# Expert biases as two float32r parts over 128 rows, in a fused encoder block with 32 experts

## The chip, the core and the metric

The kernel runs on one core of one Trainium2 chip. The metric is the device time of one execution in microseconds (us). Three executions of the kernel before took 1152.04, 1148.51 and 1156.82 us; the median is 1152.04.

## The reference

One encoder block on 256 tokens of width 1024, all in float32: a latent attention branch and a short convolution branch, both gated and merged, then a mixture of 32 experts of which each token takes 4. The part that matters here is the expert:

```python
hm = xb @ w1[e] + b1[e]                # w1[e] is 1024 x 2048, b1[e] has 2048 numbers
gate, up = hm[:, :D_FF], hm[:, D_FF:]
gate = jnp.minimum(gate, SWIGLU_LIMIT)
up = jnp.clip(up, -SWIGLU_LIMIT, SWIGLU_LIMIT)
glu = gate * jax.nn.sigmoid(SWIGLU_ALPHA * gate)
ys = ((up + 1.0) * glu) @ w2[e] + b2[e]  # w2[e] is 1024 x 1024, b2[e] has 1024 numbers
```

The weights of all experts are 32 x (8 MB + 4 MB), read once from HBM.

## The kernel before, in words

The program is written by hand for each engine, with semaphores between them. The first 160 us hold the attention and convolution branches. Their large products are done as three float32r matmuls over parts of the operands (`in_parts`, L707): ScalarE makes the upper part with a copy that writes float32r (`upper`, L459), VectorE makes the rest as whole minus upper (`lower`, L1084). Then `x1_part` (L859) multiplies by w_o in plain float32, VectorE adds the residual (`x1_add`, L1293), PE transposes (L873), and the router follows (L891 logits, L1310 to L1316 top 4, ranks by L936 to L939). In this stage SyncE (SP) issues, after `y_mm`, the router's weights (L342), the expert biases (L344, L346), and then expert weights.

The experts then run in pairs (`two_experts`, L981 on). Each expert e = 2 pair + a takes up to 64 tokens:

- `gate_up` (L930 on): two bias matmuls (L851) start the PSUM banks GATE and UP, then for eight tiles k of w1 there are four float32 matmuls (L958), on two halves of the array's columns at a time. The buffer of an even expert's w1 is `W1B`, that of an odd one `W1`. The bias matmul takes a selector `sel[a]` (64 rows x 128) as stationary operand and the biases of all experts (64 rows x 512) as moving one. Rows 0 to 31 of the biases hold the first half of each 1024 columns, rows 32 to 63 the second; the selector is one in row e for the first 64 outputs, and in row 32 + e for the others.
- `gather` (L925) picks the tokens of a later expert.
- `expert_y` (L960 on): four transposes (L966), one bias matmul for b2 (L972), a wait for ScalarE's copy of the transposed activations (L627), and eight tiles of w2 with two matmuls each (L978).
- after the second expert of a pair, four matmuls (L1010) give the tokens their sums.

In a pair the order on PE is gate_up(1), gather, expert_y(0), gate_up(0 of the next pair), expert_y(1), combine.

The weights have one buffer for the w1 of even experts (8 MB), one for the w1 of odd experts (8 MB) and one for w2 (4 MB, shared by both). SP issues one transfer per tile as soon as the tile's last reader is done, in one fixed order on one queue. A transfer that waits holds up all behind it. With w1(p,a) and w2(p,a) for pair p and expert a of it, the order around the start is w1(1,0), w1(1,1), w2(0,1), w1(2,0), w2(1,0), w1(2,1), w2(1,1), w2(2,0), and then in a loop w1(j+1,0), w2(j,1), w1(j+1,1), w2(j+1,0) from j = 2. The wait ahead of w1 is in L318 and L319, that ahead of w2 in L324 and L325.

Of the kernel before, what the change touches and what calls it, by code (L numbers as in the profile page):

```python
# [35 lines left out]
CH = 64  # L36
# [11 lines left out]
def build(nc, x, positions, norm1_g, w_in, q_a_norm_g, kv_a_norm_g, w_uq, w_ukv, q_norm_g, k_norm_g,  # L48
# [8 lines left out]
    with ctx:  # L57
# [115 lines left out]
        b1_sb = view(SM, 0, 2, 512, rows=2 * EXPERTS)  # L173
        b2_sb = SM[0:2 * EXPERTS, 1024:1536]
# [3 lines left out]
        sel = [SM[0:2 * EXPERTS, 2304 + P * i:2304 + P * (i + 1)] for i in range(2)]  # L178
        half_mask = SM[0:2 * EXPERTS, 2560:2688]
        rank = view(SM, 2688, TT, EXPERTS + 2)  # L180
        one_hot = SM[0:2 * EXPERTS, 2756:2756 + EXPERTS + 2]
# [47 lines left out]
        router_in, b1_in, b2_in = sem("router_in"), sem("b1_in"), sem("b2_in")  # L229
# [42 lines left out]
        def _(sp):  # L272
# [38 lines left out]
            def load_experts(c):  # L311
# [16 lines left out]
                if isinstance(c, int):  # L328
# [14 lines left out]
                    for i in range(2):  # L343
                        sp.dma_start(b1_sb[i * EXPERTS:(i + 1) * EXPERTS, :, :],  # L344
                                     expert_b1[0].rearrange("e (s h n) -> e s h n", s=2, h=2)[:, :, i, :]).then_inc(b1_in, 16)
                        sp.dma_start(b2_sb[i * EXPERTS:(i + 1) * EXPERTS, :],  # L346
                                     expert_b2[0].rearrange("e (h n) -> e h n", h=2)[:, i, :]).then_inc(b2_in, 16)
# [49 lines left out]
        def _(pool):  # L397
# [42 lines left out]
            for i in range(2):  # L440
                rows_i = slice(i * EXPERTS, (i + 1) * EXPERTS)

                link(pool.memset(half_mask[rows_i, i * CH:(i + 1) * CH], 1.0))
                link(pool.memset(half_mask[rows_i, (1 - i) * CH:(2 - i) * CH], 0.0))
            link(pool.memset(one_hot, 0.0))
            for i in range(2):
                part = one_hot[i * EXPERTS:(i + 1) * EXPERTS, :]
# [8 lines left out]
        def _(act):  # L456
# [141 lines left out]
            for d in range(2, KT):  # L598
                gate_sigmoid(d)
                if d + 1 < KT:  # L600
                    branches_upper(d + 1)
                if d + 2 < KT:
                    gates_upper(d + 2)
            for i in range(2):
# [54 lines left out]
        def _(pe):  # L659
# [189 lines left out]
            def bias(s, a):  # L849

                pe.matmul((GATE, UP)[s][:, :], sel[a], b1_sb[:, s, :], start=True, stop=True)  # L851
# [30 lines left out]
            def logits(t):  # L882
                for k in range(KT):
                    if t == 1 and k == KT // 2:


                        pe.wait_ge(b1_in, 32)
# [73 lines left out]
            def expert_y(pair, a):  # L961
# [10 lines left out]
                pe.matmul(YP[:, :], sel[a], b2_sb, start=True, stop=True)  # L972
# [39 lines left out]
            def experts(c):  # L1012
                pair = c * PAIRS
                if isinstance(c, int):
# [3 lines left out]
                    pe.wait_ge(b2_in, 32)  # L1018
# [20 lines left out]
        def _(dve):  # L1039
# [278 lines left out]
            def first_selectors():  # L1318

                for a in range(2):  # L1320
                    dve.tensor_scalar(sel[a], half_mask, one_hot[:, a:a + 1], None, mult).then_inc(sel_ready, 1)
# [148 lines left out]
```

## Time and profile before

| what | value |
|---|---|
| median of three runs | 1152.04 us |
| lowest, highest | 1148.51, 1156.82 us |
| span of the profiled execution | 1154.1 us |
| PE busy (matmul) | 1111.0 us, 96% |
| mean rate of all transfers | 374 GB/s |
| L851, both w1 biases | 128 records, 64.6 us busy |
| L972, b2 bias | 64 records, 35.9 us busy |

The span is that of the one execution that was profiled; no separate time is given for it, and it lies 2.1 us above the median of the three runs. A float32 matmul stands in the profile as two records, so 64 matmuls of L851 are 128 records. The records of consecutive matmuls overlap: the distance from one start to the next tells what a matmul costs, not its length. Names with `_parts` are the same memory as those without, seen as parts in float32r.

### The profile page before, as it was taken

How to read it: one execution, taken by the hardware profiler on the slowest of the kernel's cores; microseconds unless marked ns; L12 is line 12 of the kernel's file. 1: busy time of each engine (PE TensorE's matmuls, PEld its weight loads, DVE VectorE, ACT ScalarE, POOL GpSimd, SP SyncE). 2: the span in 40 equal slices, each digit the busy share in tenths (PEclk: the TensorE clock that was granted, in tenths of full speed). 3: DMA queues.
4: the chain of work that ended last, by engine and by line, in shares of the span. 5: the costliest groups of instructions: out<-in, count | busy, mean ns of one | idle time of the engine just before them, and what ended most of it. 6: DMA issues, size and time to landing. Idle time of an engine off the chain costs nothing.

```text
span 1154.1 us, 14108 instructions
## 1 busy us (share of the span) xinstructions
PE 1111.0 (96%) x5240; PEld 505.4 (44%) x5240; DVE 313.0 (27%) x644; ACT 138.7 (12%) x242; POOL 14.7 (1%) x46
## 2 busy tenths in 40 slices
PE   8999999999999999999999999999999999999997
PEld 5888986443434343434343434343424243423332
DVE  4675532212121212121212121212212131211212
ACT  2265312000000000000000000000000000000001
POOL 2100000000000000000000000000000000000000
PEclk9999999799999999999999999999999999999999
DMA  9516859699969999999999999999999999999996
GB/s 334 176 40 211 329 197 376 279 418 417 418 268 370 420 418 418 418 418 419 418 418 417 417 417 417 417 418 418 418 418 418 418 417 418 417 418 418 418 417 272
DMA packets 91098, 431.84 MB, mean 374 GB/s; under 512 B 9777, under 2 KB 19042, under 8 KB 58306
## 3 DMA queue, kind: packets, MB, share of 16 engines
q1 hardware_dynamic: 90978, 431.41, 92.5%
q0 software_dynamic: 96, 0.11, 0.2%
q8 instruction: 15, 0.25, 0.1%
q14 instruction: 9, 0.07, 0.0%
HBM read 430.44 MB, written 1.05 MB: 374 GB/s over the span
## 4 chain that ended last, share of the span: by engine, by line
PE 69%; DMA 14%; SPq 12%; DVE 2%; issue 2%; ACT 1%; POOL 0%; ACTq 0%; DVEq 0%
PE bank L958 25%; DMA W<-in_expert_w 14%; PE bank L978 14%; PE bank L707 7%; SPq L325 7%; PE bank L925 5%; SPq L319 4%; PE bank L851 3%; PE bank L1010 3%; PE bank L859 2%; PE bank L972 1%; PE bank L737 1%; PE bank L683 1%; PE bank L748 1%; PE bank L757 1%
## 5 line engine op out<-in xcount | busy, mean ns | idle before, releaser
L978 PE MATMUL bank<-W,W1B 128*64 128x512 f32 x1024 | 227.8, 596 | 9.5 <-ACT W1B L627 9.0
L958 PE MATMUL bank<-W1B,HT 128*64 128x512 f32 x1024 | 227.2, 596 | 7.3 <-DMA W1B<-in_expert_w 7.3
L958 PE MATMUL bank<-W,HT 128*64 128x512 f32 x1024 | 226.3, 598 | 1.5 <-DMA W<-in_expert_w 1.0
L1366 DVE TENSOR_SCALAR HT<-bank 128x512 f32<-128x512 f32 x32 | 22.1, 691 | 472.2 <-PE bank L958 472.2
L978 PEld LDWEIGHTS bank<-W,W1B 128*64 128x64 f32 x1024 | 71.3, 137 | 163.3 <-issue 150.1
L958 PEld LDWEIGHTS bank<-W1B,HT 128*64 128x64 f32 x1024 | 70.8, 137 | 161.2 <-issue 138.8
L958 PEld LDWEIGHTS bank<-W,HT 128*64 128x64 f32 x1024 | 72.0, 138 | 153.8 <-issue 145.3
L622 ACT ACTIVATE YB<-HT 128x512 f32<-128x512 f32 x32 | 20.2, 630 | 600.1 <-DVE HT L1366 600.1
L1010 PE MATMUL bank<-OT,YB 128*128 128x512 f32 x128 | 58.7, 601 | 13.3 <-DVE OT L1385 13.3
L1385 DVE COPY OT<-bank 64x512 f32<-64x512 f32 x32 | 21.9, 683 | 168.7 <-PE bank L978 168.7
L851 PE MATMUL bank<-W1B 64*128 64x512 f32 x128 | 64.6, 624 | 1.6 <-DVE HT L1370 1.6
L925 PEld LDWEIGHTS bank<-W1B,H 128*128 128x128 f32 x480 | 54.7, 192 | 12.2 <-issue 12.2
L925 PE MATMUL bank<-W1B,H 128*128 128x128 f32 x480 | 57.6, 278 | 0.0
L1406 DVE TENSOR_TENSOR X<-bank,X 128x512 f32<-128x512 f32 x64 | 44.3, 692 | 27.8 <-PE bank L1010 27.8
L630 ACT ACTIVATE OT<-bank 64x512 f32<-64x512 f32 x32 | 19.0, 593 | 237.3 <-PE bank L978 237.3
L1010 PEld LDWEIGHTS bank<-OT,YB 128*128 128x128 f32 x128 | 23.0, 189 | 49.9 <-issue 49.9
L707 PE MATMUL bank<-W1B_parts,W_parts 128*128 128x256 f32 x144 | 40.4, 281 | 0.0
L707 PE MATMUL bank<-W1B_parts 128*128 128x256 f32 x144 | 40.3, 280 | 0.0
L851 PEld LDWEIGHTS bank<-W1B 64*128 64x128 f32 x128 | 21.5, 188 | 41.1 <-issue 41.0
L707 PE MATMUL bank<-W_parts 128*128 128x256 f32 x264 | 37.5, 288 | 0.0
L1370 DVE TENSOR_SCALAR HT<-bank 128x512 f32<-128x512 f32 x32 | 22.1, 691 | 54.1 <-PE bank L966 52.6
L972 PE MATMUL bank<-W1B 64*128 64x512 f32 x64 | 35.9, 641 | 0.0
(209 smaller groups left out, 763.4 us busy)
## 6 DMA issues: line engine op xcount, KB each, us to landing
W1B<-in_expert_w SPq DMA_DIRECT2D x128, 1024.0 KB, 18.8
W<-in_expert_w SPq DMA_DIRECT2D x128, 1024.0 KB, 18.8
W<-in_expert_w SPq DMA_DIRECT2D x256, 512.0 KB, 16.8
W<-in_w_in SPq DMA_DIRECT2D x8, 1024.0 KB, 11.6
W<-in_w_in SPq DMA_DIRECT2D x2, 2048.0 KB, 18.0
W<-in_w_o SPq DMA_DIRECT2D x2, 2048.0 KB, 12.5
W1B<-in_w_in SPq DMA_DIRECT2D x1, 2048.0 KB, 24.5
W<-in_w_o_mla SPq DMA_DIRECT2D x1, 2048.0 KB, 7.9
```

What stands on the lines that cost most here:

```text
L319: sp.dma_start(w1_of[a][:, k, :], expert_w1[0, ds(j * 2 + a, 1), k * P:(k + 1) * P, :].rearrange("a p n -> p (a n)")).then_inc(w1_in[a][k] ...
L325: sp.dma_start(w2_sb[:, k, :], expert_w2[0, ds(j * 2 + a, 1), k * P:(k + 1) * P, :].rearrange("a p n -> p (a n)")).then_inc(w2_in[k], 16)
L707: ins = pe.matmul(dst, w[i].bitcast(part32), v[j].bitcast(part32), start=(first and n == 0), stop=(last and n == 2))
L851: pe.matmul((GATE, UP)[s][:, :], sel[a], b1_sb[:, s, :], start=True, stop=True)
L859: last = pe.matmul(bank[4 + 2 * t + i][:, :], mergedT[:, k, t * P:(t + 1) * P], w_o_sb[i][:, k, :], start=(k == 0), stop=(k == KT - 1))
L925: last = pe.matmul(dst, h_sb[:, t, k * P:(k + 1) * P], pick[:, t, :], start=(t == 0), stop=(t == TT - 1))
L958: last = pe.matmul(dst[g * CH:(g + 1) * CH, :], xT[:, k, a * CH:(a + 1) * CH], w1_of[a][:, k, at:at + 512], start=False, stop=True, skip_g ...
L972: pe.matmul(YP[:, :], sel[a], b2_sb, start=True, stop=True)
L978: last = pe.matmul(YP[i * CH:(i + 1) * CH, :], actT[:, q, g * CH:(g + 1) * CH], w2_sb[:, k, 512 * i:512 * i + 512], start=False, stop=True ...
L1010: pe.matmul(dsts[i][:, :], comb[:, t, :], y_sb[:, i, :], start=True, stop=True).then_inc(comb_mm, 1)
L1366: dve.tensor_scalar(gate_sb, GATE[:, :], LIMIT, None, ALU.min).then_inc(gate_ready, 1)
L1406: dve.tensor_tensor(x_sb[:, t, cols], dsts[i][:, :], x_sb[:, t, cols], add).then_inc(added, 1)
```

## The change

The biases are loaded twice, on rows 0 to 63 and on rows 64 to 127 (eight transfers on SP instead of four). ScalarE rounds the upper copy to float32r in place; of the lower copy it writes the rounded values into a spare place (`b_up` in the memory of HT), and VectorE subtracts them, so that rows 64 to 127 hold the rest. The selector and its mask get 128 rows, with the same ones in both halves. Each bias is then added by one matmul in float32r over 128 rows, in place of a float32 matmul over 64 rows. PE's order of matmuls stays; the first bias matmul waits for the two parts instead of the transfer.

```diff
--- before.py
+++ after.py
@@ -170,15 +170,21 @@
         comb = view(YB, 512, TT, P)
         pick_w = view(YB, 768, TT, P)
-        b1_sb = view(SM, 0, 2, 512, rows=2 * EXPERTS)
-        b2_sb = SM[0:2 * EXPERTS, 1024:1536]
+        b_sb = SM[:, 0:1536]
+        b1_sb = view(SM, 0, 2, 512)
+        b2_sb = SM[:, 1024:1536]
+        SM_PARTS = W1B_PARTS[:, KT * 2 * FF:]
+        UPS, LOWS = slice(0, 2 * EXPERTS), slice(2 * EXPERTS, 4 * EXPERTS)
+        b_parts = SM_PARTS[:, 0:1536]
+        b1_parts, b2_parts = view(SM_PARTS, 0, 2, 512), SM_PARTS[:, 1024:1536]
+        b_up = HT_PARTS[:, 0:1536]
-        sel = [SM[0:2 * EXPERTS, 2304 + P * i:2304 + P * (i + 1)] for i in range(2)]
-        half_mask = SM[0:2 * EXPERTS, 2560:2688]
+        sel = [SM_PARTS[:, 2304 + P * i:2304 + P * (i + 1)] for i in range(2)]
+        half_mask = SM[:, 2560:2688]
         rank = view(SM, 2688, TT, EXPERTS + 2)
-        one_hot = SM[0:2 * EXPERTS, 2756:2756 + EXPERTS + 2]
+        one_hot = SM[:, 2756:2756 + EXPERTS + 2]
 
         logit = view(OT, 0, TT, EXPERTS)
         mask = view(OT, 64, TT, EXPERTS)
@@ -226,7 +232,8 @@
         gates_in = [sem(f"gates_in{i}") for i in range(4)]
         mla_in, cnv_in = sem("mla_in"), sem("cnv_in")
         wo_in = [sem(f"wo_in{i}") for i in range(2)]
-        router_in, b1_in, b2_in = sem("router_in"), sem("b1_in"), sem("b2_in")
+        router_in, b_in_up, b_in_low = sem("router_in"), sem("b_in_up"), sem("b_in_low")
+        b_up_ready, b_low_ready = sem("b_up_ready"), sem("b_low_ready")
         w1_in = [[sem(f"w1{'ab'[a]}_in{k}") for k in range(KT)] for a in range(2)]
         w2_in = [sem(f"w2_in{k}") for k in range(KT)]
         stored = [sem(f"stored{n}") for n in range(2 * TT)]
@@ -340,11 +347,12 @@
 
                     sp.wait_ge(y_mm, KT)
                     sp.dma_start(rw_sb, rows(router_w[0])).then_inc(router_in, 16)
-                    for i in range(2):
-                        sp.dma_start(b1_sb[i * EXPERTS:(i + 1) * EXPERTS, :, :],
-                                     expert_b1[0].rearrange("e (s h n) -> e s h n", s=2, h=2)[:, :, i, :]).then_inc(b1_in, 16)
-                        sp.dma_start(b2_sb[i * EXPERTS:(i + 1) * EXPERTS, :],
-                                     expert_b2[0].rearrange("e (h n) -> e h n", h=2)[:, i, :]).then_inc(b2_in, 16)
+                    for g in range(4):
+                        i, rows_g, landed = g % 2, slice(g * EXPERTS, (g + 1) * EXPERTS), b_in_up if g < 2 else b_in_low
+                        sp.dma_start(b1_sb[rows_g, :, :],
+                                     expert_b1[0].rearrange("e (s h n) -> e s h n", s=2, h=2)[:, :, i, :]).then_inc(landed, 16)
+                        sp.dma_start(b2_sb[rows_g, :],
+                                     expert_b2[0].rearrange("e (h n) -> e h n", h=2)[:, i, :]).then_inc(landed, 16)
                     load_w1(0, 0, range(3, KT - 1), free=True)
                     load_w2(0, 0)
 
@@ -437,14 +445,14 @@
 
             pool.wait_ge(o_mm, HEADS)
             link(pool.memset(rank[:, :, EXPERTS:], -1.0))
-            for i in range(2):
-                rows_i = slice(i * EXPERTS, (i + 1) * EXPERTS)
-
-                link(pool.memset(half_mask[rows_i, i * CH:(i + 1) * CH], 1.0))
-                link(pool.memset(half_mask[rows_i, (1 - i) * CH:(2 - i) * CH], 0.0))
+            for g in range(4):
+                i, rows_g = g % 2, slice(g * EXPERTS, (g + 1) * EXPERTS)
+
+                link(pool.memset(half_mask[rows_g, i * CH:(i + 1) * CH], 1.0))
+                link(pool.memset(half_mask[rows_g, (1 - i) * CH:(2 - i) * CH], 0.0))
             link(pool.memset(one_hot, 0.0))
-            for i in range(2):
-                part = one_hot[i * EXPERTS:(i + 1) * EXPERTS, :]
+            for g in range(4):
+                part = one_hot[g * EXPERTS:(g + 1) * EXPERTS, :]
                 link(pool.affine_select(out=part, in_=part, compare_op=ALU.not_equal, fill=1.0,
                                         base=0, pattern=[[-1, EXPERTS + 2]], channel_multiplier=1))
             pool.sem_inc(consts2, 1)
@@ -601,6 +609,11 @@
                     branches_upper(d + 1)
                 if d + 2 < KT:
                     gates_upper(d + 2)
+            act.wait_ge(gate_mm, KT)
+            act.wait_ge(b_in_low, 64)
+            upper(b_up[LOWS, :], b_sb[LOWS, :]).then_inc(b_up_ready, 1)
+            act.wait_ge(b_in_up, 64)
+            upper(b_parts[UPS, :], b_sb[UPS, :]).then_inc(b_up_ready, 1)
             for i in range(2):
                 for t in range(TT):
 
@@ -848,7 +861,7 @@
 
             def bias(s, a):
 
-                pe.matmul((GATE, UP)[s][:, :], sel[a], b1_sb[:, s, :], start=True, stop=True)
+                pe.matmul((GATE, UP)[s][:, :], sel[a].bitcast(part32), b1_parts[:, s, :].bitcast(part32), start=True, stop=True)
 
             def x1_part(t, i, tiles):
 
@@ -884,7 +897,8 @@
                     if t == 1 and k == KT // 2:
 
 
-                        pe.wait_ge(b1_in, 32)
+                        pe.wait_ge(b_up_ready, 2)
+                        pe.wait_ge(b_low_ready, 1)
                         pe.wait_ge(sel_ready, 1)
                         bias(0, 0)
                     pe.wait_ge(x1T_ready, 2 * (k // 4) + t + 1)
@@ -969,7 +983,7 @@
 
                     pe.wait_ge(y_low, e)
                     pe.wait_ge(y_high, e)
-                pe.matmul(YP[:, :], sel[a], b2_sb, start=True, stop=True)
+                pe.matmul(YP[:, :], sel[a].bitcast(part32), b2_parts.bitcast(part32), start=True, stop=True)
                 pe.wait_ge(actT_ready, e + 1)
                 for k in range(KT):
                     pe.wait_ge(w2_in[k], e * 16 + 16)
@@ -1015,7 +1029,6 @@
                     pe.wait_ge(h2_ready, TT)
                     pe.wait_ge(pick_ready, 1)
                     gather_tile(1, gathered)
-                    pe.wait_ge(b2_in, 32)
                 else:
 
                     pe.wait_ge(xT_ready, pair * 2)
@@ -1318,7 +1331,7 @@
             def first_selectors():
 
                 for a in range(2):
-                    dve.tensor_scalar(sel[a], half_mask, one_hot[:, a:a + 1], None, mult).then_inc(sel_ready, 1)
+                    dve.tensor_scalar(sel[a].bitcast(part32), half_mask, one_hot[:, a:a + 1], None, mult).then_inc(sel_ready, 1)
 
             def get_rank(t):
 
@@ -1335,6 +1348,8 @@
 
             dve.wait_ge(consts2, 1)
             first_selectors()
+            dve.wait_ge(b_up_ready, 1)
+            lower(b_parts[LOWS, :], b_sb[LOWS, :], b_up[LOWS, :]).then_inc(b_low_ready, 1)
             dve.wait_ge(rb_in, 16)
             x1_add(0, 0)
             x1_add(1, 0)
@@ -1380,7 +1395,7 @@
                 if next_col is not None:
 
                     dve.wait_ge(w2_used, used + 1)
-                    dve.tensor_scalar(sel[a], half_mask, one_hot[:, next_col], None, mult).then_inc(sel_ready, 1)
+                    dve.tensor_scalar(sel[a].bitcast(part32), half_mask, one_hot[:, next_col], None, mult).then_inc(sel_ready, 1)
                 dve.wait_ge(w2_used, used + KT)
                 dve.tensor_copy(y_sb[a * CH:(a + 1) * CH, 0, :], YP[0:CH, :]).then_inc(y_low, 1)
 
```

The added work has three places, all before the experts. On SP, the transfers behind `y_mm`, before:

```order
L342 DMA W1B<-in_router_w 128x8x32 [waits y_mm]
L344 DMA W1B<-in_expert_b 32x2x512
L346 DMA W1B<-in_expert_b 32x512
L344 DMA W1B<-in_expert_b 32x2x512
L346 DMA W1B<-in_expert_b 32x512
L319 DMA W1B<-in_expert_w 128x2048 x4
L325 DMA W<-in_expert_w 128x1024 [waits w2_used] x8
```

and now:

```order
L349 DMA W1B<-in_router_w 128x8x32 [waits y_mm]
L352 DMA W1B<-in_expert_b 32x2x512
L354 DMA W1B<-in_expert_b 32x512
L352 DMA W1B<-in_expert_b 32x2x512
L354 DMA W1B<-in_expert_b 32x512
L352 DMA W1B<-in_expert_b 32x2x512
L354 DMA W1B<-in_expert_b 32x512
L352 DMA W1B<-in_expert_b 32x2x512
L354 DMA W1B<-in_expert_b 32x512
L326 DMA W1B<-in_expert_w 128x2048 x4
L332 DMA W<-in_expert_w 128x1024 [waits w2_used] x8
```

Four more issues stand ahead of the twelve weight tiles. On ScalarE (ACT), between the last gate of the branches and the squares of the new residual (L622 now, L609 before):

```order
L467 ACTIVATE W1B_parts<-W 128x1024 [waits y_mm]
L591 ACTIVATE H<-bank 128x512 [waits merged,gate_mm]
L467 ACTIVATE HT_parts<-W1B 64x1536 [waits b_in_low,gate_mm]
L467 ACTIVATE W1B_parts<-W1B 64x1536 [waits b_in_up]
L622 ACTIVATE H,ss<-X 128x512 [waits x1_ready] x3
L627 ACTIVATE H<-X,rs 128x1024 [waits rs_ready]
```

The two rows of 64x1536 are new, and the squares stand behind them. On VectorE (DVE), between the last merge and the sums of the residual (L1306 now, L1293 before):

```order
L1282 TENSOR_TENSOR H<-H,bank 128x512 [waits y_mm,sig_ready]
L1283 TENSOR_TENSOR W1B<-H 128x256 [waits dve_step]
L1334 TENSOR_SCALAR W1B_parts<-W1B 128x128 [waits consts2]
L1334 TENSOR_SCALAR W1B_parts<-W1B 128x128
L1097 TENSOR_TENSOR W1B_parts<-W1B,HT_parts 64x1536 [waits b_up_ready]
L1306 TENSOR_TENSOR X<-bank,X 128x512 [waits x1_mm,rb_in]
L1306 TENSOR_TENSOR X<-bank,X 128x512 [waits x1_mm] x2
```

The row of 64x1536 is new, and with it a wait ahead of the first sum.

## Rows read from the trace of the kernel before

**Rows 1.** The page, part 2: rate of all transfers in 40 slices of 28.9 us.

```profile
GB/s 334 176 40 211 329 197 376 279 418 417 418 268 370 420 418 418 418 418 419 418 418 417 417 417 417 417 418 418 418 418 418 418 417 418 417 418 418 418 417 272
```

**Rows 2.** Windows of us: length, then busy us (records) by engine, clock, DMA share, GB/s.

```profile
324.00:334.00 10.00, 9.43 (x46) 3.36 (x44) 3.04 (x5) 1.50 (x3) 0.00 (x0) 1.00 0.07 25
...
364.00:367.00 3.00, 3.00 (x15) 1.06 (x16) 2.77 (x5) 0.00 (x0) 0.00 (x0) 1.00 0.38 124
367.00:770.00 403.00, 393.19 (x1772) 150.07 (x1768) 88.12 (x179) 27.40 (x49) 0.00 (x0) 1.00 1.02 416
770.00:1142.00 372.00, 354.27 (x1556) 127.93 (x1552) 77.75 (x154) 24.95 (x45) 0.00 (x0) 1.00 1.02 417
```

**Rows 3.** Chain of waits: start us, us, what ran or landed.

```profile
117.84 45.22 PE bank L707 x384
...
343.23 1.91 PE bank L851 x4
345.14 13.88 PE bank L958 x64
...
403.03 13.88 PE bank L958 x64
...
856.59 24.70 DMA W<-in_expert_w
...
916.82 24.71 DMA W<-in_expert_w
```

**Rows 4.** Timeline of SP, 325 to 345: start us, us, what was issued.

```profile
332.76 6.34 SPq L325 DMA_DIRECT2D W<-in_expert_w  x8
```

**Rows 5.** Timeline of PE and ACT, 270 to 345, with idle time before and its releaser.

```profile
305.28 1.12 PE L972 MATMUL bank<-W1B 64*128 64x512 f32 x2
305.39 0.60 ACT L627 ACTIVATE W1B<-bank 128x512 f32<-128x512 f32 x1 [2.84 <-PE bank L966]
...
306.33 7.09 PE L978 MATMUL bank<-W,W1B 128*64 128x512 f32 x32
...
330.92 0.59 ACT L627 ACTIVATE W1B<-bank 128x512 f32<-128x512 f32 x1
...
331.64 7.09 PE L978 MATMUL bank<-W,W1B 128*64 128x512 f32 x32 [0.57 <-ACT W1B L627]
```

**Rows 6.** Timeline of PE, 160 to 262.

```profile
183.50 1.04 PE L873 MATMUL bank<-ident,X 128*128 128x128 f32 x8
...
196.03 1.12 PE L851 MATMUL bank<-W1B 64*128 64x512 f32 x2
...
204.05 2.07 PE L851 MATMUL bank<-W1B 64*128 64x512 f32 x2
...
225.71 1.98 PE L851 MATMUL bank<-W1B 64*128 64x512 f32 x4 [1.55 <-DVE HT L1370]
```

**Rows 7.** Timeline of DVE, 160 to 232.

```profile
170.04 0.69 DVE L1293 TENSOR_TENSOR X<-bank,X 128x512 f32<-128x512 f32 x1 [5.33 <-PE bank L859]
...
204.46 0.42 DVE L1333 TENSOR_SCALAR W1B<-slots,W1B 128x64 f32<-128x64 f32 x2
```

**Rows 8.** Timeline of SP, 150 to 460.

```profile
165.53 0.58 SPq L346 DMA_DIRECT2D W1B<-in_expert_b  x1
```

**Rows 9.** Line L346, the b2 transfers.

```profile
DMA to landing us min/median/max: 3.1/3.2/3.3
```

**Rows 10.** Groups by line and form: busy us, mean ns of one, then idle before.

```profile
L1084 DVE TENSOR_TENSOR W_parts<-W,W1B_parts 128x2048 fp32r<-128x2048 f32 x6 | 13.7, 2290 | 9.1 <-ACT W1B_parts L459 9.1
...
L459 ACT ACTIVATE W1B_parts<-W 128x2048 fp32r<-128x2048 f32 x6 | 11.4, 1900 | 0.0
```

**Rows 11.** Windows of us around the two stretches of lower clock, columns as in rows 2.

```profile
197.00:211.00 14.00, 14.00 (x55) 11.33 (x56) 4.06 (x19) 4.30 (x5) 0.00 (x0) 0.51 0.51 215
...
226.00:232.00 6.00, 6.00 (x18) 1.76 (x18) 2.52 (x10) 0.00 (x0) 0.00 (x0) 0.72 1.01 426
```

**Rows 12.** Timeline of PE, 818 to 884, a w1 tile late in the run.

```profile
848.72 1.94 PE L958 MATMUL bank<-W1B,HT 128*64 128x512 f32 x8 [0.55 <-DMA W1B<-in_expert_w]
```

## The prediction

> **What bounds the kernel now.** I looked first at the rate of all transfers over time. From the twelfth slice on it is flat at about 418 GB/s but for the last one [rows 1]: the experts' weights stream in at the most that this trace shows. The finer windows say the same: from 367 to 1142 us the transfers' share is 1.02, while PE is busy 98% of the first and 95% of the second part [rows 2]. So two resources are nearly full, and the question is which of them waits for the other, and when.
>
> The chain of waits answers it. Up to about 770 us it is all PE: a pair of experts takes 403.03 - 345.14 = 57.9 us. From about 850 on it goes through landings of w1 tiles, and a pair takes 916.82 - 856.59 = 60.2 us [rows 3]. A pair reads 24 MB, 25.17 million bytes, and at 418 GB/s that is 60.2 us too. So PE alone needs 57.9 us, the transfers 60.2. PE is behind at the start because of the branches, gains 2.3 us per pair, and catches up near 770. From then on, nothing on PE can shorten the run.
>
> What PE can shorten are the holes in the stream before it is steady. There are two: 324 to 334 us with a share of 0.07 (9.3 us idle), and 364 to 367 with 0.38 of 1.02 (1.9 us idle) [rows 2]. The first ends with the issue at 332.76 of w2(2,0) [rows 4], whose buffer PE frees tile by tile in expert_y(1,1), which starts at 331.64 [rows 5]. w1(3,0), whose buffer has long been free, stands behind it in SP's order. The second hole ends in the same way with w2(2,1), freed by expert_y(2,0). After 367 the backlog lasts. **The end of the run is therefore the time at which PE lets the stream restart, plus bytes over a fixed rate.** Whatever PE gains before 332.8 comes off the end one for one, and the gain between this restart and the next as far as the second hole is idle.
>
> **The change, part by part.**
>
> *A bias pair for w1.* Before, it takes 1.91 us [rows 3], in four records. A float32 record of 512 columns costs 13.88 / 32 = 0.434 us in L958 (64 records, two at a time) [rows 3], so 1.74 are passes and 0.17 is the change of weights. In float32r, 384 matmuls of 256 columns and 128 rows took 45.22 us, 0.118 each [rows 3]; 512 columns are then 0.236. The new pair is 2 x 0.236 + 0.17 = 0.64 us. It saves 1.27. No row shows a float32r matmul of 512 columns. The ends are 0.236 and, if it only drops one of two records, 0.434; then the pair saves 0.87. I take the first, since L707 is the same kind and only shorter. (With the second the whole sum below is 6.4 us instead of 8.6: it stays in the range.)
>
> *The b2 bias.* It stands between the transposes and the wait for ScalarE's copy. In expert_y(1,0) it starts at 305.28 and L978 at 306.33; the copy ran from 305.39 to 305.99 [rows 5]. In expert_y(1,1) the copy ended at 331.51 and L978 followed 0.13 later, after 0.57 us idle. So with a short bias L978 starts at about 306.12 in the first case and unchanged in the second. The b2 bias saves 0.2 us for even experts and nothing for odd ones; what is late next is the copy.
>
> *A pair of experts on PE* gets 2 x 1.27 + 0.2 = 2.7 us shorter, 55.2 instead of 57.9. Multiplied by 16 that would be 43 us, which is not the gain.
>
> *Gain up to 331.64.* The first expert's gate bias (196.03) saves 0.87 - 0.24 = 0.6. Its up bias (204.05) takes 2.07 us since the clock stood at 1.2 GHz (granted clock 0.51 from 197 to 211) [rows 6, 11]. A short one would end before 204.88, when VectorE is done with the picks for which the next matmuls wait [rows 7]; so it saves 1.0, not 1.4. Then there are four bias pairs, of experts (0,1), (1,0), (1,1) and (2,0): 4 x 1.27 = 5.1. Two b2 biases of even experts: 0.4. Sum 7.1 us. The first hole starts 1.6 us earlier (its transfers were released by the first expert) and ends 7.1 earlier: 9.3 shrinks to 3.8, so it is deep enough.
>
> *Between the holes* there are one pair, (2,1), and one even b2: 1.5 us of 1.9 idle. Total: **8.6 us**.
>
> *The transfers.* Four more issues of about 0.6 us each follow 165.53 [rows 8], so the last biases are issued at about 168 and land 3.3 us later [rows 9], near 171.5. The twelve weight tiles behind are issued 2.4 us later. They end at about 196 instead of 194, and the idle stretch on the transfers' side before 212 (share 0.51 from 197 to 211) [rows 11] takes that in. I cost it at nothing. Were there no such stretch, it would cost 2.4 us.
>
> *The parts.* ScalarE rounds 64x1536 twice, VectorE subtracts once. Bounded from above by the 128x2048 forms, that is 1.9, 1.9 and 2.3 us [rows 10]. VectorE would be done by 171.5 + 1.9 + 2.3 = 175.7, and the residual's first sum, at 170.04 before, moves to 175.7 [rows 7]. Its first reader on PE, the transposes, starts at 183.50 [rows 6], because w_o matmuls fill PE until then. 7 us of slack hide it. GpSimd's added fills lie near 100 us, the selectors' 64 more rows add nothing to the 512-column work beside them.
>
> **Result.** 1152.0 - 8.6 = 1143.4 us against the median (1145.5 by the profiled execution, whose span of 1154.1 is 2.1 above it).
>
> **Rivals.**
>
> 1. *More low clock in the stretch that PE paces.* Before 225.71 PE sat idle for 1.55 us, and from 226 to 232 the granted clock was 0.72 in the mean, a part of it at 1.2 GHz [rows 6, 11]: 6 x 0.28 = 1.7 us of work at 2.4 GHz lost. The 0.57 us idle before L978 [rows 5] grows to 1.2 with the short b2 bias, next to short transposes. It may bring such a dip in each pair: two of them cost 3.4 us before the second hole closes. Time 1147. Against it: 1.2 is less than 1.55. Chance 0.15.
>
> 2. *The restart isn't PE's.* If the stream's end depended on something else, the holes would stay and PE would only wait longer from 500 us on. Time 1152. Against it: the issue follows the first tile of expert_y(1,1) by 1.1 us [rows 4, 5]. Chance 0.1.
>
> 3. *A gain of more than the sum.* From 197 to 211 the clock was 0.51 [rows 11], 14 x 0.49 = 6.9 us lost just where PE counts. Shifted starts could break this up, and all runs differ by 8 us already. Time 1137. For it speaks only that the stretch depends on short idle times around 194 us. Chance 0.1.
>
> 4. *Slower: the clock falls in the late part.* After the change PE gains 5.0 us per pair on the transfers and catches up after about 17 / 5.0 = 3.4 pairs, near 530 us: before, it made up (770 - 345) / 57.9 = 7.3 pairs of 2.3 us each, 17 us. For the last ten pairs it waits at nearly every w1 tile: one lands each 2.5 us and takes 1.74. If the waits lower the clock, a tile takes 3.5 us. PE has 5.0 us to spare in a pair, so the point from which it decides is three of sixteen tiles at 1.2 GHz (3 x 1.74 = 5.2). With six there would be 10.4 - 5.0 = 5.4 us per pair, 54 in ten: about 1197. The trace speaks against it: with 0.55 us of waiting at a tile [rows 12] the granted clock from 770 to 1142 is 1.00 [rows 2]. And PE, once late, has no waits that could lower its clock. Chance 0.05. The Trainium skill ("TensorE: Matmul & The Clock Gate", the section on HAM oscillation) warns of exactly this: where the compute of a tile is shorter than the wait for the next one, the clock can fall back at every tile. [...]
>
> That the matmul stays in the slow form is part of rival 2's time: nothing saved.
>
> **Chances and range.** Forecast 0.6, rivals 0.15, 0.1, 0.1, 0.05. A comparison of this kernel can tell about 1% from no change, that is 11.5 us, and faster than 1140.5 counts as faster. The forecast of 1143.4 with runs that differ by 4 us to either side falls below that in about one of five cases (0.12), rival 3 adds most of its 0.1. Faster 0.21, within 1% 0.73, slower 0.06. The range goes from 1138 (the forecast less its spread, close to rival 3) to 1152 (rival 2).
>
> **What would show it.** Right: a bias has one record, with 0.64 us from the first of a pair to L958's; pairs on PE take about 55 us until about 530 us and 60.2 after it; expert_y(1,1) starts near 324.5, and the idle hole of the transfers around 323 is 4 us long; after that no window under 415 GB/s; PE's busy time falls by 96 x 0.63 = 60 us, or somewhat less, while the span falls by 9. Wrong: a stream that idles 9 us there as before, a float32r bias of over 0.4 us, residual sums after 183 us, or a granted clock below 1.00 after 400 us.

## The result and the profile after

The changed kernel took 1140.07 us (median of five, 1139.6 to 1140.28). Beside it the kernel before took 1148.62 (1148.26 to 1156.82). The ratio is 0.9904, with a 95% interval of 0.9878 to 0.9931. The medians differ by 8.55 us. The profiled execution has a span of 1137.9 us, 16.2 us below that of before; nearly half of this gap is not the change's gain on a like execution, as will be seen.

From the page of the changed kernel (engines' busy time, and the rate of all transfers in 40 slices, here of 28.4 us):

```profile
PE 1046.8 (92%) x5144; PEld 481.2 (42%) x5144; DVE 315.2 (28%) x645; ACT 141.6 (12%) x244; POOL 17.8 (2%) x52
...
GB/s 333 184 24 211 325 180 400 387 415 418 418 373 403 417 418 418 418 416 418 418 419 418 418 418 418 418 417 417 418 417 418 417 417 418 417 417 418 418 419 263
```

96 records fewer, and 64 us less of PE's busy time. Part of the 64 is low clock in the profiled execution of before; against a trace at full clock it is 48 (below). In rows 1 the twelfth slice, with the first hole, had 268 GB/s, and the twelfth slice now has 373. The windows of rows 2 in the changed kernel, with those in which its own first hole lies (PE, PEld, DVE, ACT and POOL busy, granted clock, share and GB/s of the transfers):

```profile
316.00:320.00 4.00, 3.05 (x14) 1.09 (x16) 1.72 (x4) 0.82 (x2) 0.00 (x0) 1.00 0.54 194
320.00:324.00 4.00, 4.00 (x20) 1.19 (x16) 0.00 (x0) 0.00 (x0) 0.00 (x0) 1.00 0.94 304
...
324.00:334.00 10.00, 9.17 (x36) 3.60 (x36) 5.00 (x13) 0.59 (x1) 0.00 (x0) 1.00 1.03 424
...
353.00:354.00 1.00, 1.00 (x8) 0.38 (x6) 0.00 (x0) 0.00 (x0) 0.00 (x0) 1.00 0.87 266
...
364.00:367.00 3.00, 3.00 (x16) 1.01 (x14) 0.00 (x0) 0.00 (x0) 0.00 (x0) 1.00 1.01 426
367.00:770.00 403.00, 370.32 (x1728) 141.62 (x1726) 90.24 (x182) 27.42 (x49) 0.00 (x0) 1.00 1.02 418
```

The hole is about 2 us of idle time around 318 us, where before there were 9.3 at 324 [rows 2]; the second is below 1 us, at 353. After that the stream runs at 418 GB/s to the end. The chain of waits of the changed kernel (start, us, what), to be held against rows 3:

```profile
329.01 13.88 PE bank L972 x64
...
383.98 13.88 PE bank L972 x64
...
481.86 2.81 PE bank L992 x12
486.57 2.64 SPq L332
...
508.46 24.65 DMA W1B<-in_expert_w
...
568.72 24.62 DMA W1B<-in_expert_w
```

While PE sets the pace a pair takes 383.98 - 329.01 = 54.97 us; from about 485 us on the chain goes mostly over issues of weight tiles (`SPq`) and their landings, and a pair takes 568.72 - 508.46 = 60.26 us, as before.

### The profile page after: what moved, and what is told of

Same layout as the page of the kernel before. It is cut to its first block, busy times and chain, and to the rows that moved or that the text cites. A ratio compares the mean times of both kernels' runs of the same rounds, so it can differ in the third digit from the quotient of the medians.

```text
span 1137.9 us, 13932 instructions
## 1 busy us (share of the span) xinstructions
PE 1046.8 (92%) x5144; PEld 481.2 (42%) x5144; DVE 315.2 (28%) x645; ACT 141.6 (12%) x244; POOL 17.8 (2%) x52
## 3 DMA queue, kind: packets, MB, share of 16 engines
HBM read 430.83 MB, written 1.05 MB: 380 GB/s over the span
## 4 chain that ended last, share of the span: by engine, by line
PE 45%; DMA 25%; SPq 23%; issue 3%; DVE 2%; ACT 1%; ACTq 0%; DVEq 0%
DMA W1B<-in_expert_w 22%; SPq L332 15%; PE bank L972 15%; PE bank L992 9%; PE bank L720 8%; SPq L326 7%; PE bank L872 2%; DMA W<-in_expert_w 2%; PE bank L939 2%; PE bank L1024 2%; PE bank L750 1%; PE bank L696 1%; DVE HT L1381 1%; ACT W1B L640 1%; PE bank L761 1%
## 5 line engine op out<-in xcount | busy, mean ns | idle before, releaser
L992 PE MATMUL bank<-W,W1B 128*64 128x512 f32 x1024 | 228.5, 596 | 31.6 <-ACT W1B L640 30.3
L972 PE MATMUL bank<-W1B,HT 128*64 128x512 f32 x1024 | 233.4, 598 | 22.2 <-DMA W1B<-in_expert_w 22.2
L972 PE MATMUL bank<-W,HT 128*64 128x512 f32 x1024 | 229.8, 597 | 11.0 <-DMA W<-in_expert_w 11.0
L992 PEld LDWEIGHTS bank<-W,W1B 128*64 128x64 f32 x1024 | 72.1, 137 | 169.9 <-issue 150.0
L972 PEld LDWEIGHTS bank<-W,HT 128*64 128x64 f32 x1024 | 69.4, 137 | 163.1 <-issue 122.8
L720 PEld LDWEIGHTS bank<-W_parts 128*128 128x128 f32 x264 | 34.2, 191 | 1.3 <-issue 0.8
L864 PE MATMUL bank<-W1B_parts 128*128 128x512 f32 x64 | 28.0, 516 | 1.5 <-DVE HT L1385 1.5
L872 PE MATMUL bank<-W,W1B 128*128 128x512 f32 x64 | 28.0, 593 | 0.0
```

The lines of the kernel that those rows point to most:

```text
L720: ins = pe.matmul(dst, w[i].bitcast(part32), v[j].bitcast(part32), start=(first and n == 0), stop=(last and n == 2))
L864: pe.matmul((GATE, UP)[s][:, :], sel[a].bitcast(part32), b1_parts[:, s, :].bitcast(part32), start=True, stop=True)
L872: last = pe.matmul(bank[4 + 2 * t + i][:, :], mergedT[:, k, t * P:(t + 1) * P], w_o_sb[i][:, k, :], start=(k == 0), stop=(k == KT - 1))
L972: last = pe.matmul(dst[g * CH:(g + 1) * CH, :], xT[:, k, a * CH:(a + 1) * CH], w1_of[a][:, k, at:at + 512], start=False, stop=True, skip_g ...
L992: last = pe.matmul(YP[i * CH:(i + 1) * CH, :], actT[:, q, g * CH:(g + 1) * CH], w2_sb[:, k, 512 * i:512 * i + 512], start=False, stop=True ...
```

## The experiments

All are compared with runs of the kernel before on the same chip.

### A second trace of the kernel before, and the bias matmuls in float32

The first copy has no edit:

> The kernel before, unchanged, to get a second trace of it. Theory A (the two stretches of 1.2 GHz near 200 and 228 us belong to the one execution that was profiled, which was the slowest of all, 1156.8 us): a trace with a granted clock of 0.999 or more has a span near 1146 us (1148.4 less the 2.2 us by which the changed kernel's time of 1140.07 exceeds its span of 1137.9), gate_up of expert (0,0) starts near 204 to 205 us, and the hole in the transfers ends near 325. Theory B (the low clock is this kernel's own, and the change removed it): span 1150 or more, with a clock of 0.992 to 0.996.

Measured: 1150.86 us (1148.01 to 1156.47, ten executions). The profiled one took 1156.4, had a span of 1154.0, and shows the low clock again:

```profile
197.00:211.00 14.00, 14.00 (x55) 11.28 (x56) 4.08 (x20) 4.36 (x5) 0.02 (x1) 0.51 0.51 217
226.00:232.00 6.00, 6.00 (x16) 1.85 (x18) 2.69 (x10) 0.00 (x0) 0.00 (x0) 0.72 1.01 423
```

(the windows of rows 11 in the copy). So the low clock was not that of a single execution. But it isn't in each one either. Over all 98 executions of the kernel before and its copies that ran in these experiments, the time goes with the mean granted clock of the execution: 51 at 0.999 or 1.000 (median 1148.8 us), 17 at 0.997 or 0.998 (1150.5), 9 at 0.995 or 0.996 (1153.6), 21 at 0.994 or less (1156.4). Both theories hold in part: A for the fastest half, B in that the low clock is a habit of this kernel. The profiled execution of rows 1 to 12 is of the last group (mean clock 0.992), whose median lies 7.7 us above that of the first.

The second kernel keeps everything of the change but the float32r passes:

```diff
-pe.matmul((GATE, UP)[s][:, :], sel[a].bitcast(part32), b1_parts[:, s, :].bitcast(part32), start=True, stop=True)
+pe.matmul((GATE, UP)[s][:, :], sel[a], b1_parts[:, s, :], start=True, stop=True)
-pe.matmul(YP[:, :], sel[a].bitcast(part32), b2_parts.bitcast(part32), start=True, stop=True)
+pe.matmul(YP[:, :], sel[a], b2_parts, start=True, stop=True)
```

> The changed kernel with all three bias matmuls of an expert in plain float32 over the 128 rows of the two parts: all that was added ahead of the experts stays, only the short pass is undone. Theory A (the gain is the length of the passes, the added work is hidden): 1148.5 us, as before, within 1. Rival C (the added loads and conversions cost something, or 128 rows matter): above 1150. Rival D (the gain comes from something else in the change, such as the starts in the router's stage): near 1140.

Measured: 1147.18 us (1146.47 to 1147.72, ten executions), ratio 0.9975 (0.9959 to 0.999). Without the short pass 7.1 of the 8.55 us are gone: theory A. Nor do the added loads and conversions cost anything that shows: a kernel further below (`rows64`) keeps them with float32 over 64 rows, and its executions at 0.999 or more have a median of 1148.7 us, against 1148.8 before. The remaining 1.5 us therefore come with the 128 rows, and with them all ten executions have a clock of 0.999 or more. Its trace is the one to hold against the changed kernel's, since both have the full clock. PE's timeline, first of the float32 kernel with 128 rows, at expert (2,0) and (1,1):

```profile
306.39 13.95 PE L972 MATMUL bank<-W1B,HT 128*64 128x512 f32 x64
322.77 7.09 PE L992 MATMUL bank<-W,W1B 128*64 128x512 f32 x32 [0.76 <-ACT W1B L640]
```

and the same of the changed kernel:

```profile
299.90 0.73 PE L864 MATMUL bank<-W1B_parts 128*128 128x512 f32 x2
300.57 13.95 PE L972 MATMUL bank<-W1B,HT 128*64 128x512 f32 x64
...
316.95 7.09 PE L992 MATMUL bank<-W,W1B 128*64 128x512 f32 x32 [1.39 <-ACT W1B L640]
```

expert_y(1,1) starts 5.8 us earlier. The bias pair takes 300.57 - 299.90 = 0.67 us. The idle time before L992 of this odd expert grew from 0.76 to 1.39, by as much as the short b2 bias ends earlier, so the b2 bias gains nothing there. PE's busy time is 1095.2 us with the float32 biases over 128 rows and 1046.8 in the changed kernel, 48 us less.

### One bias at a time

With the b2 bias alone back in float32 (the second pair of lines above):

> The changed kernel with the b2 bias back in float32 over the 128 rows; the w1 biases stay in float32r. Theory A: the b2 bias saves 0.2 us in each even expert and nothing in odd ones, where PE waits for ScalarE's copy, so 0.6 us is lost: 1140.7. Rival (all biases count alike): a third of 8.5 us is lost, 1143.

Measured: 1140.71 us (1140.66 to 1141.06). That is the number of theory A, but its reason doesn't hold in the trace: in an even expert the stretch from the transposes to L992 takes 1.39 us with the float32 b2 bias and 1.37 with the short one, not 0.2 more, and gate_up(0,0), ahead of any b2 bias, already starts at 203.01 instead of 202.85. So the agreement is in part luck, and where all of the 0.6 us goes stays open. With the w1 biases alone back (the first pair of lines):

> The changed kernel with the w1 biases back in float32 over the 128 rows; the b2 bias stays in float32r. Theory A: 0.6 us of gain, 1147.9. Rival (all biases count alike): 1145.7.

Measured: 1146.80 us (1146.08 to 1147.92), 0.4 us below the kernel with all of them in float32, whose executions overlap with these. The w1 biases carry the gain, and the b2 bias brings half a microsecond at most; the traces give its format less than 0.1. (The absolute time is 1.1 below the expected 1147.9, since that left out the 1.5 us of the 128 rows.)

### The float32r bias twice

Each w1 bias matmul is issued twice in a row.

> The changed kernel with each float32r bias matmul for w1 issued twice (the second starts the bank anew, the result is the same). Theory A (what counts is PE's time until the stream restarts, 0.24 us for each of about 12 more matmuls): 1140.1 + 2.7 = 1142.8, and the late part doesn't change. If a float32r bias cost nothing on the path: 1140.1. If each of the 64 counted: 1155.

Measured: 1142.87 us (1142.57 to 1143.47), 2.8 us more. In its trace expert_y(1,1) starts at 319.25 instead of 316.95, 2.3 us later, and a last pair stands between the holes. Only the matmuls ahead of the restarts count.

### The order of the loads

```diff
                 load_w2(1, 1)
+                load_w1(3, 0)
                 load_w2(2, 0)
-                with sp.Fori(2, PAIRS - 1) as j:
+                load_w1(3, 1)
+                load_w2(2, 1)
+                load_w2(3, 0)
+                with sp.Fori(3, PAIRS - 1) as j:
```

> The kernel before with another order of seven of SP's loads: w1(3,0) ahead of w2(2,0), and w1(3,1) ahead of w2(2,1); from w2(3,0) on the order is the old one. Both w1 buffers are free earlier than the w2 buffer, so the two holes in the transfers near 324 and 364 us should close. Theory A (the end is the restart of the stream plus bytes over 418 GB/s): the 9.3 and 1.9 us of idle share go, 1148.5 - 11 = 1137.5 us, with the slow float32 biases. Rival (the run is bound by PE's work): no gain, 1148.5.

> The changed kernel with the same order of loads. Theory A: the change gains only by the holes and by the first restart (w1(1,0), which follows PE). With the holes closed the change is worth only what moves that first restart, 1 to 2 us: 1136 us, against 1137.5 for the other with this order. Rival (shorter biases are worth 8.5 us in themselves): 8.5 us less than the kernel before with this order, 1129.

Measured: 1147.25 us (1145.59 to 1151.24) and 1137.06 us (1136.73 to 1138.41). Theory A in this form fell: the first kernel gained about 2 us (its executions at full clock have a median of 1146.6, against 1148.8), not 11, and the second came to 1137.06, near the expected 1136, but 10 us below the other and not 1.5, which by itself is what the rival would have. The windows of the first show why:

```profile
360.00:380.00 20.00, 20.00 (x90) 6.61 (x88) 1.07 (x3) 0.59 (x1) 0.00 (x0) 1.00 1.01 414
380.00:400.00 20.00, 18.60 (x72) 6.52 (x70) 8.04 (x18) 2.09 (x4) 0.00 (x0) 1.00 0.75 290
400.00:420.00 20.00, 20.00 (x108) 9.13 (x106) 4.15 (x7) 1.23 (x2) 0.00 (x0) 1.00 0.94 383
```

The holes are gone from 324 and 364 us, and there is one at 385, at the place where the order goes back to the old one, and w2(3,0) waits for PE in front of w1(4,0). As these windows read, a hole is where PE's backlog shows: the stream is ahead of PE by more than the buffers hold in this order. Moving it back by a pair lets PE make up 60.2 - 57.9 = 2.3 us with float32 biases, 5.2 with float32r, and that fits what was gained (about 2, and 3.0, as no more than 3 were left). So it should need five or six pairs to clear the 11 us. The next two kernels keep the other order up to pair 8, and up to pair 5 in the changed one:

```diff
-                load_w2(2, 0)
-                with sp.Fori(2, PAIRS - 1) as j:
+                with sp.Fori(2, 8) as j:
+                    load_w1(j + 1, 0)
+                    load_w2(j, 0)
+                    load_w1(j + 1, 1)
+                    load_w2(j, 1)
+                load_w2(8, 0)
+                with sp.Fori(8, PAIRS - 1) as j:
```

> The kernel before with the other order of loads (w1 of the next pair ahead of w2 of this one) kept up to pair 8, six pairs instead of one. With one pair the idle stretch of the transfers did not go, it moved from 324 to 384 us and the time fell by about 2 us only. Theory A2 (the stream is held at the order's change until PE has come up; each pair by which this comes later lets PE make up 60.2 - 57.9 = 2.3 us): 6 x 2.3 = 13.9 us cover the 11.2 us of the two holes, so the holes are gone and the time is 1148.5 - 11 = 1137.5 us (1137 to 1140), with the slow float32 biases. Rival (PE's work sets the time, however the loads stand): 1146 to 1148.

> The changed kernel with the other order kept up to pair 5. Theory A2: with one pair of it (1137.06) PE made up nearly all that was left (5.2 us in a pair), so this gains at most 1 us more: 1136.0 to 1137.0, and less than 2 us from the kernel before with the order kept up to pair 8. Rival (the short biases are worth 7 to 8 us in themselves): 7 us or more below that kernel.

Measured: 1139.37 us (1138.91 to 1141.32, ratio 0.9881, interval 0.9842 to 0.992) and 1137.15 us (1137.03 to 1137.46). This is the clearest answer: with slow float32 biases on 64 rows, and all of PE's work as before, the kernel is as fast as the changed one, and the short biases are then worth 2.2 us, where the rival has 7 or more. The windows of the first:

```profile
324.00:334.00 10.00, 9.17 (x37) 3.24 (x38) 2.30 (x5) 0.59 (x1) 0.00 (x0) 1.00 1.02 423
364.00:367.00 3.00, 3.00 (x12) 1.00 (x12) 0.29 (x1) 0.20 (x1) 0.00 (x0) 1.00 1.01 421
700.00:720.00 20.00, 20.00 (x102) 8.99 (x100) 4.84 (x8) 1.82 (x3) 0.00 (x0) 1.00 0.96 370
```

Both holes are full, and only between 700 and 720, where the order goes back, is some 1 us idle. The changed kernel with the order moved by one pair (1137.06) is the best version found, 3.0 us below the changed kernel; more pairs bring nothing.

### Where the low clock went

In the kernel with the added work but all biases in float32 on rows 0 to 63:

```diff
-pe.matmul(..., sel[a].bitcast(part32), b1_parts[:, s, :].bitcast(part32), ...)
+pe.matmul(..., sel[a][0:2 * EXPERTS, :], b1_parts[0:2 * EXPERTS, s, :], ...)
```

and the same for b2.

> The changed kernel with all bias matmuls in plain float32 on rows 0 to 63 alone, as before; all that was added ahead of the experts stays. It leaves out the lower part of the biases. The 37 executions of the kernel before that have a clock on record spread from 1147.9 to 1157.7 us with granted clocks of 0.992 to 1.000, those of the float32 kernel over 128 rows from 1146.5 to 1147.7 with 0.999 or more. Theory E (the 128 rows of the first expert's bias matmul near 196 us keep the clock up there): the spread is back, some executions at 1153 or more. Rival F (the added work or the changed start times do it): none above 1150. In both cases the fastest are near 1148, since a matmul over 64 rows next to ones over 128 costs about 0.4 us more in a pair.

(The executions of the kernel before with a clock on record were 57 by then, not 37.) Measured: 1149.29 us, from 1148.25 to 1157.27; five of ten executions below 0.999. The windows of the profiled one, at 1157.27 us:

```profile
190.00:197.00 7.00, 6.26 (x31) 4.17 (x31) 3.56 (x14) 0.72 (x2) 0.03 (x1) 1.00 1.00 400
197.00:211.00 14.00, 14.00 (x54) 10.90 (x54) 3.78 (x17) 4.36 (x5) 0.53 (x1) 0.54 0.56 224
```

The spread is back with the 64 rows, so neither the added work nor the later first sum had removed it. Then one matmul alone, the first gate bias near 196 us, was put back on 128 rows (`sel[0], b1_parts[:, 0, :]`):

> The kernel of the run on rows 0 to 63 (float32, lower parts left out), in which one single matmul, the first expert's gate bias near 196 us, runs over all 128 rows again. With 64 rows everywhere 5 of 10 executions had a granted clock below 0.999 and took up to 1157 us; with 128 rows everywhere none of 10. Theory E1 (that one matmul, the last one ahead of the stretch that starts at 197 us, decides): all executions at 0.999 or more, 1148 to 1149.5 us. Theory E2 (it is the other bias matmuls, or the sum of them): the spread stays, some at 1153 or more.

Measured: 1149.55 us (1147.78 to 1152.82). Five of ten are below 0.999 again, but none below 0.996, where the kernel before has 29 of 98. Neither E1 nor E2 is right alone: by the mean clocks the long stretches of 1.2 GHz did not come, and short ones stayed. Ten executions are few for this, and none with a low clock was traced. In the profiled one, at 1148.24 us, the clock is full:

```profile
197.00:211.00 14.00, 14.00 (x85) 8.27 (x86) 4.46 (x21) 4.25 (x5) 0.28 (x1) 1.00 0.83 328
```

Which of the others removes the short ones was not tried.

One trace speaks against the rows as the whole answer. The changed kernel with the order of loads moved by one pair has all its bias matmuls over 128 rows and differs from the changed kernel only in loads after 300 us. Yet two of its six executions are below 0.999, and the profiled one, at 1138.41 us, has a low clock near 198 us:

```profile
190.00:200.00 10.00, 9.27 (x49) 7.27 (x49) 4.99 (x21) 3.47 (x6) 0.56 (x1) 0.87 0.97 388
200.00:210.00 10.00, 9.41 (x56) 5.58 (x57) 3.01 (x14) 1.50 (x3) 0.00 (x0) 0.96 0.67 269
```

So with 128 rows the low clock is rarer and its stretch shorter, but it is not excluded, and what decides it stays open. The other run is the second copy of the kernel before:

> The kernel before once more, for a trace of an execution with a clock of 0.999 or more (about half of them). If it is one: span 1145.6 to 1146.9 us, no stretch at 1.2 GHz from 197 to 210 us, gate_up of expert (0,0) starts near 204.5, expert_y(1,1) near 324. If it is a slow one again, the same as before.

Measured: 1148.98 us (1148.66 to 1155.52). The profiled execution had a clock of 0.995 and 1153.2 us, so it gave no trace at full clock; what it adds is that the low stretch can also be shorter than in rows 11 (0.71 from 195 to 200 us, 0.61 to 205, then 1.00).

## Why the prediction was right and wrong

**The bound, right.** The stream's restart sets the end until PE has caught up. A pair on PE takes 54.97 us (forecast 55.2), the chain leaves PE at about 485 us (forecast 530), and the late part keeps 60.2 us a pair. The one claim that was too strong is that the holes are SP's order: they are PE's backlog, and the order only says where it shows. For the prediction it made no difference; for the experiment on the order it did. The first hole shrank to about 2 us where 3.8 were forecast, because at full clock it starts from less than the 9.3 of rows 2. The float32 kernel over 128 rows has 14 x (1 - 0.49 / 1.02) = 7.3 us, and the short passes take 5.1 of them:

```profile
318.00:332.00 14.00, 12.41 (x55) 4.45 (x52) 3.91 (x7) 2.09 (x4) 0.00 (x0) 1.00 0.49 175
```

**The bias pair, right.** 0.64 us forecast. At expert (0,1), in PE's timeline of the changed kernel, it is 219.00 - 218.35 = 0.65:

```profile
218.35 0.72 PE L864 MATMUL bank<-W1B_parts 128*128 128x512 f32 x2 [1.55 <-DVE HT L1385]
219.00 13.95 PE L972 MATMUL bank<-W,HT 128*64 128x512 f32 x64
...
236.56 0.60 PE L980 MATMUL bank<-ident,HT 128*128 128x128 f32 x4
236.92 0.48 PE L986 MATMUL bank<-W1B_parts 128*128 128x512 f32 x1
237.93 7.09 PE L992 MATMUL bank<-W,W1B 128*64 128x512 f32 x32 [0.53 <-ACT W1B L640]
```

**The b2 bias, right in size, not in cause.** From the transposes to L992 of an even expert there are now 1.37 us, before 1.58: the 0.2 us forecast. But in the float32 kernel over 128 rows it is 1.39: the rows, not the format, shorten this stretch.

**The sum, right in all, with some terms under the wrong cause.** The kernel before with the order kept up to pair 8 does the same work on PE as the kernel before, and its trace has the full clock in this stretch. PE's timeline, with the starts of gate_up(0,0), expert_y(1,1) and expert_y(2,0):

```profile
204.16 13.95 PE L963 MATMUL bank<-W1B,HT 128*64 128x512 f32 x64
...
323.90 7.09 PE L983 MATMUL bank<-W,W1B 128*64 128x512 f32 x32 [0.57 <-ACT W1B L632]
...
356.47 7.09 PE L983 MATMUL bank<-W,W1B 128*64 128x512 f32 x32
```

With float32 over 128 rows the same three start at 203.60, 322.77 and 354.96, in the changed kernel at 202.85, 316.95 and 347.86. That gives, in us:

| stretch | forecast | from 64 rows float32 to the changed kernel | with the 128 rows alone |
|---|---|---|---|
| up to gate_up(0,0) | 1.6 | 1.3 | 0.6 |
| from there to expert_y(1,1), the first restart | 5.5 | 5.6 | 0.6 |
| from there to expert_y(2,0), the second | 1.5 | 1.7 | 0.4 |
| sum | 8.6 | 8.6 | 1.5 |

The forecast put all of it down to shorter passes, but 1.5 us of it come with the 128 rows, for which the prediction had no term, and 7.1 with the format. At the head the gate bias gave its 0.6, but the up bias nothing by its length (1.0 was forecast, from the execution with the low clock), since PE now waits for VectorE's picks:

```profile
200.90 2.02 PE L929 MATMUL bank<-W1B,H 128*128 128x128 f32 x16 [0.59 <-DVE W1B L1346]
```

So it is in part luck that the forecast total of 8.6 matches the 8.55 of the medians: what the up bias and the b2 biases did not give, the rows did.

**The transfers and the parts, right.** ScalarE's first conversion ran at 171.09, VectorE's subtraction at 172.61, and the first sum, put at 175.7 by the bounds, at 174.39, 9.1 us before its reader. The added transfers cost nothing that shows, as the kernel with float32 over 64 rows has it. VectorE's timeline, changed kernel:

```profile
172.61 1.75 DVE L1097 TENSOR_TENSOR W1B_parts<-W1B,HT_parts 64x1536 fp32r<-64x1536 f32 x1 [7.88 <-ACT HT_parts L467]
174.39 0.69 DVE L1306 TENSOR_TENSOR X<-bank,X 128x512 f32<-128x512 f32 x1
```

**The base and what a measurement can tell: here it failed.** The step that failed is the first number of the result line, 1152.0, and with it the 1% that the prediction took for what can be told from no change. 1152.04 is the median of three executions that, by their times, belong to three groups which differ by stretches of low clock. At full clock the kernel before takes 1148.8, so the base was 3.2 us too high. Less 8.6 that is 1140.2, against 1140.07 measured. For the 1% no row was given. The changed kernel's executions lie within 0.7 us, and its gain of 0.96% stands clear of noise (interval 0.9878 to 0.9931): the kernel did get faster, where the prediction gave 0.73 to "within 1%" and 0.21 to "faster". The signs were in rows 11 and in the spread of 8 us. The prediction worked out 6.9 + 1.7 us of loss at the low clock for its rivals, and did not see that the slowest execution, 1156.8, less this loss is 1148.2, about the fastest of the three. It also set the span of 1154.1 beside the median as if a span were a time. In the changed kernel the time lies 2.2 us above the span (1140.07 against 1137.9), in the copy of the kernel before 2.4 (1156.4 against 1154.0), so the profiled execution was a slow one of over 1156 us and not one close to the median. The same shows in the start of expert_y(1,1), expected near 324.5 from 331.64 in that execution: at full clock it starts at 323.90 without the change and at 316.95 with it.

**Rival 3, given 0.1,** is what the profiled executions show: in the changed kernel the clock is full in the very windows of rows 11:

```profile
197.00:211.00 14.00, 13.41 (x82) 7.63 (x83) 4.46 (x21) 4.19 (x5) 0.00 (x0) 1.00 0.88 339
226.00:232.00 6.00, 6.00 (x32) 2.00 (x30) 0.00 (x0) 0.00 (x0) 0.00 (x0) 1.00 1.01 418
```

Against the executions of before with a mean clock of 0.996 or less (30 of 98, 1152.8 us and more) the changed kernel is 13 to 18 us faster. Of that 8.6 is the sum above, and the rest is the low clock. It became rare with bias matmuls over 128 rows, but the trace near 198 us above shows that it can still come. The rival's own reason, shifted starts, was not shown.

**Rivals 1, 2 and 4.** Rival 2 falls with the issues of w2(2,0), the last of which ends at 330.22 us with float32 over 128 rows and at 324.40 in the changed kernel, 5.8 earlier like expert_y(1,1), and with the bias twice. For rival 1, the idle time before odd L992 grew to 1.39 us (forecast 1.2) and no dip came. For rival 4, late in the run PE waits about 0.55 us at most w1 tiles, with PE busy 557.02 of the 620 us from 500 to 1120, and the clock stays at 1.00. The rule of the Trainium skill ("TensorE: Matmul & The Clock Gate", HAM oscillation) is for tiles whose compute is shorter than the wait for the next one. Here a tile keeps PE busy for 1.94 us, more than three times the wait (and 1.74 of each 2.5 us were forecast), so it is not the case that the rule describes, and the trace agrees in that the clock doesn't fall. A longer wait came up in the changed kernel with the order kept up to pair 5: PE waited 3.70 us for w2, and the clock was 0.50 from 432 to 436 us, which also agrees (four matmuls of a w2 tile take about 1.1 us):

```profile
431.85 8.78 PE L997 MATMUL bank<-W,W1B 128*64 128x512 f32 x28 [3.70 <-DMA W<-in_expert_w]
...
440.79 1.08 PE L997 MATMUL bank<-W,W1B 128*64 128x512 f32 x4 [0.17 <-DMA W<-in_expert_w]
```

```profile
432.00:434.00 2.00, 2.00 (x6) 0.56 (x8) 0.01 (x1) 0.00 (x0) 0.00 (x0) 0.50 1.03 412
434.00:436.00 2.00, 2.00 (x6) 0.47 (x4) 0.27 (x1) 0.00 (x0) 0.00 (x0) 0.50 1.02 408
```

That cost nothing that shows, since PE had time to spare: the kernel took 1137.15 us with mean clocks of 0.994 to 0.997, against 1137.06 with one pair and 0.997 or more.

## What to carry to other kernels

When two resources are both nearly full, find out how long each is the bound and what hands over; work saved on the one that only leads at the start is worth only what it brings forward the last restart of the other, here 7.1 of the 48 us that the short passes take off PE's busy time. An idle stretch on the other side may be had more cheaply by order: here a queue's order that lets the stream run ahead until the slower engine has caught up gave about the same with no arithmetic changed. Before a forecast, look at the profiled execution's mean clock and at how its time (not its span) stands to the others: a median over a few executions that differ in clock is no base for a sum of a few microseconds.

## What the hardware showed that was not expected

- A float32 matmul over 64 rows between ones over 128 rows cost more than one over 128 rows. From the b2 transposes to the bias matmul there were 0.53 us with 64 rows and 0.44 with 128, from the bias to the next matmul 1.05 and 0.95, and a pair of experts took 57.9 against 57.5 us with the same number of float32 records.
- With all bias matmuls over 128 rows 2 of 44 executions were below 0.999 in mean granted clock (the changed kernel, float32 over 128 rows, one bias at a time, the bias twice, and the order moved by one pair). With 64 rows 47 of 98 were (kernel before), and 5 of 10 in the kernel that has float32 biases with the lower part left out. Not counted is the changed kernel with the order kept up to pair 5: all four of its executions were below 0.999, and in its trace the low clock lies behind waits of 3.7 us for w2 near 430 and 490 us, with 1.00 from 190 to 211.
- The clock fell near 197 us in the kernel before although PE was busy for 6.27 of the 7 us from 190 to 197, with no single idle time above 0.73 us in them.
